# Every second group of a weight stream is issued by another engine's DMA queue

**Trace summary.** One profiled execution on the slowest core, in us unless ns is written; L12 is line 12 of the kernel. 1 busy time (PEld: TensorE's weight loads), 2 busy tenths in 40 slices (PEclk: granted clock), 3 DMA queues, 4 the chain that ended last, 5 costly groups with the idle time before them and its releaser, 6 DMA issues.

```text
span 794.4 us, 7409 instructions; the slowest of 8 cores (791.8 to 794.4 us)
## 1 busy us (share of the span) xinstructions
PE 521.3 (66%) x3160; PEld 238.6 (30%) x3160; DVE 214.6 (27%) x509; ACT 66.2 (8%) x171; POOL 48.3 (6%) x46
## 2 busy tenths in 40 slices
PE   2999988887985668656669967486666233323333
PEld 2866762333331323222247422123432000000000
DVE  3101000012101211111100010043587943444435
ACT  0000000002002210100000000001122100000001
POOL 1010000000000000000000000000032111122300
PEclk9999998998997987878789998777695555555555
DMA  8999999999999999999999999999999999999994
GB/s 259 345 339 337 343 326 344 347 345 344 343 349 338 341 342 353 347 351 341 344 352 340 347 339 344 345 347 342 344 340 344 340 347 334 349 342 351 343 342 148
DMA packets 20575, 267.24 MB, mean 336 GB/s; under 512 B 3302, under 2 KB 4155, under 8 KB 4800
## 3 DMA queue, kind: packets, MB, share of 16 engines
q1 hardware_dynamic: 14704, 198.96, 72.7%
q0 software_dynamic: 5264, 67.65, 24.7%
q10 hardware_dynamic: 576, 0.18, 0.1%
HBM read 266.50 MB, written 0.28 MB: 336 GB/s over the span
## 4 chain that ended last, share of the span: by engine, by line
DMA 67%; PE 28%; DVE 2%; ACT 1%; issue 1%; SPq 0%; DVEq 0%; POOLq 0%
DMA t_ring<-stream 42%; DMA t_ring<-peer_uv,t_experts 16%; PE big L586 9%; PE acc L551 8%; DMA t_ring<-peer_uv,t_last_rows 5%; DMA t_ring_flat<-stream 4%; PE big L599 4%; PE big L743 2%; PE big L900 1%; DVE t_ring L1370 1%; PE fold L540 1%; PE att L634 1%; PE att L854 0%; PE att L644 0%; PE att L676 0%
## 5 line engine op out<-in xcount | busy, mean ns | idle before, releaser
L900 PE MATMUL big<-t_ring,t_diag 128*32 128x512 f32 x256 | 62.4, 1060 | 116.6 <-DVE t_diag L1376 112.9
L551 PE MATMUL acc<-t_ring,t_x_own 128*32 128x512 f32 x528 | 74.6, 663 | 36.4 <-DMA t_ring<-stream 36.3
L1370 DVE CUSTOM_DVE_ANT_0 t_ring<-t_ring,t_x_rep 128x2048 f32<-128x2048 f32 x32 | 73.3, 2292 | 72.4 <-DMA t_ring<-peer_uv,t_experts 72.2
L1070 DVE STREAM_TRANSPOSE t_partial<-acc 128x512 f32<-128x512 f32 (+1 forms) x37 | 25.9, 700 | 226.7 <-PE acc L551 195.3
L1430 POOL DMA_INDIRECT t_ring<-peer_uv,t_experts x30 | 35.3, 1176 | 656.6 <-DVE t_experts L1343 538.3
L900 PEld LDWEIGHTS big<-t_ring,t_diag 128*32 128x32 f32 x256 | 6.8, 140 | 171.9 <-DVE t_diag L1376 164.2
L586 PE MATMUL big<-t_x_all,t_ring 128*128 128x256 f32 x224 | 53.0, 397 | 1.1 <-DMA t_ring<-stream 1.1
L586 PEld LDWEIGHTS big<-t_x_all,t_ring 128*128 128x128 f32 x224 | 44.0, 199 | 10.5 <-issue 2.6
L599 PE MATMUL big<-t_ring,t_x_all 128*128 128x512 f32 x96 | 45.3, 626 | 0.0
L551 PE MATMUL acc<-t_ring,t_o_nsa 128*32 128x512 f32 x128 | 22.3, 792 | 31.8 <-DMA t_ring<-stream 31.6
L551 PE MATMUL acc<-t_ring,t_y_sum 128*32 128x512 f32 x128 | 19.8, 731 | 23.5 <-DMA t_ring<-stream 22.6
(11 more groups left out here) (246 smaller groups left out, 463.3 us busy)
## 6 DMA issues: line engine op xcount, KB each, us to landing
t_ring<-stream SPq DMA_DIRECT2D x57, 2048.0 KB, 35.2
t_ring<-stream SPq DMA_DIRECT2D x13, 4096.0 KB, 33.8
t_ring<-stream SPq DMA_DIRECT2D x8, 1024.0 KB, 35.2
t_ring_mid<-stream SPq DMA_DIRECT2D x5, 1024.0 KB, 34.3
t_ring_flat<-stream SPq DMA_DIRECT2D x5, 1024.0 KB, 40.6
t_x_all<-x_all SPq DMA_DIRECT2D x1, 2048.0 KB, 11.4
t_mem_t<-mem_t SPq DMA_DIRECT2D x1, 2048.0 KB, 34.1
t_ring<-stream SPq DMA_DIRECT2D x1, 896.0 KB, 14.1
```

What stands on the lines that cost most here:

```text
L551: mm = pe.matmul(acc[lit(name) % 2][j * TOK:(j + 1) * TOK, :], tokens[:, GRP * m + j, :], w[:, j * 512:(j + 1) * 512], start=m == 0, stop= ...
L900: mm = pe.matmul(big[1][q * TOK:(q + 1) * TOK, :], diag[:, pair % 2, j, :], rows[:, q * 512:(q + 1) * 512], start=pair + j == 0, stop=pair ...
L1070: dve.transpose(partial[:, n % 2, 0:cols], acc[n % 2][:, 0:cols]).then_inc(acc_taken[n % 2], 1)
L1370: dve.tensor_tensor_reduce(rows, rows, x2_rep[:, :], 1.0, 0.0, ALU.mult, ALU.add, dots[:, pair, j:j + 1]).then_inc(dotted, 1)
```

**Timings so far.**

| what | value |
|---|---|
| time, median of 3 | 797.2 us |
| the profiled execution: time / span of its slowest core | 796.34 us / 794.4 us |
| TensorE matmul busy | 521.3 us (66%) |
| VectorE busy | 214.6 us (27%) |
| ScalarE busy, instructions | 66.2 us (8%), 171 |
| bytes read from HBM, mean rate | 266.50 MB, 336 GB/s |
| SyncE's and ScalarE's queue, bytes | 198.96 MB, 0.18 MB |
| chain that ended last: DMA / TensorE | 67% / 28% of the span |

**Task.**

```python
proj = x @ w_in
y_nsa = nsa_attention(proj[..., :OFF_NSA_KV], ...) @ w_branch_nsa
y_mla = mla_attention(proj[..., OFF_MLA_Q:OFF_MLA_KV], ...) @ w_branch_mla
mg = sigmoid(proj[..., OFF_MERGE:])                       # 2 gates of 2048
mix = (mg[0] * y_nsa + mg[1] * y_mla) @ w_mix_out
x = layer_norm(ALPHA * x + mix)
x = layer_norm(ALPHA * x + memory_attention(x, mem, ...))
x = layer_norm(ALPHA * x + peer_ffn(x, ...))              # 8 heads, 16 experts each
```

**Patch.** The schedule of slots stays as it is. Among the groups of the stream behind the last unit of `q1`, every second one is looked at; where there is a projection whose last unit comes at or after the one that must be done before the slots are free, and at least 8 units ahead of the group, ScalarE issues the group behind the fold of the earliest such projection. That is so for 20 groups between units 15 and 108. SyncE issues all others, in their old order.

```diff
+FOLDED_BY_ACT = [n for n in LAST if n[0] in "qanb" and n[1:] in ("0", "1", "2", "3")] + ["r0", "r1"]
+
+def issued_by_act():
+    issues, groups = {}, [u for u in sorted(WIDTH) if LAST["q1"] < u < WEIGHT_UNITS and u not in (MEM_FROM, LATE_FROM)]
+    for u in groups[::2]:
+        free = max(FREE_AFTER[u], FREE_AFTER[groups[max(groups.index(u) - 2, 0)]])
+        known = [n for n in FOLDED_BY_ACT if free <= LAST[n] <= u - 8]
+        if known:
+            issues.setdefault(min(known, key=LAST.get), []).append(u)
+    return issues
+
+ACT_ISSUES = issued_by_act()
+BY_ACT = {u for units in ACT_ISSUES.values() for u in units}
...
+        def load_units(eng, u):
+            wait_slot_free(eng, u)
+            floats = KD * SMALL if u == 0 else WIDTH[u] * UNIT
+            eng.dma_start(place_of_all(u)[:, 0:floats], a["stream"][:, u * UNIT:u * UNIT + floats]).then_inc(unit_in[SLOT[u]], 16)
...
-                if u in WIDTH:
-                    wait_slot_free(sp, u)
-                if u not in WIDTH:
-                    continue
-                floats = KD * SMALL if u == 0 else WIDTH[u] * UNIT
-                sp.dma_start(place_of_all(u)[:, 0:floats], a["stream"][:, u * UNIT:u * UNIT + floats]).then_inc(unit_in[SLOT[u]], 16)
+                if u in WIDTH and u not in BY_ACT:
+                    load_units(sp, u)
...
                 act.activation(dst, fold[n % 2][:, 0:cols], func, scale=scale).then_inc(fold_taken[n % 2], 1)
+                for u in ACT_ISSUES.get(name, ()):
+                    load_units(act, u)
```

**After the run.** Change in run time: +0.77%.

| | before | with the change |
|---|---|---|
| time, median | 797.01 us (796.02 to 799.79, 10 runs) | 803.39 us (799.13 to 806.02, 10 runs) |
| ratio, 95% interval | | 1.0077 [1.0058, 1.0097] |
| profiled execution: span of the slowest core | 794.4 us | 803.1 us |
| spans of all cores in it | 791.8 to 794.4 us | 794.9 to 803.1 us |
| bytes on SyncE's / ScalarE's queue | 198.96 / 0.18 MB | 155.96 / 43.17 MB |

The kernel became 0.8% slower.

The account below looks back on a forecast made before the run. Between about 80 and 400 us the DMA engines, busy 0.98 to 1.00, were taken to set the pace, not the issuing engine. On the path, removed 0 and added 0 from 797.2 us; predicted 798 us, range 791 to 806.

Parts of the forecast that it names:

- likeliest case: Whole kernel: time stays within 0.5% of before, chance 0.53; point forecast 798 us.
- The step that failed: Between about 80 and 400 us: ScalarE is busy at most 9.65 of 40 us, so the moved issues fit.
- The step that followed from it: On the path: 0 us; with 35 us queued, issues some units late should not let the DMA engines run dry.
- higher rate: Stream: two queues going from 343 to 349 GB/s over 280 us would give 5 us, about 792; faster by over 0.5%: 0.2.
- The overtaking: Shared DMA engines: ScalarE's group overtakes SyncE's queued ones, which land up to 6 us later per group; TensorE catches up.
- The slower way: Stream: reordering holds slots for units not needed yet, engines idle about 6 us: about 803 us; slower by over 0.5%: 0.27.

**Why the prediction was right in its range and wrong in its likeliest case.**

**The main cause.** ScalarE issued two of its 20 groups too late, those of units 19 and 23 (a unit is 1 MB of the weight stream; each of these groups brings two). They were tied to the copy with which ScalarE ends the projection q1, its fold. ScalarE comes to that fold only behind three other copies, the first of which waited 28.8 us for a transpose. The groups went out from 83.2 us on, where SyncE had sent them at 53.4 and 63.6 us. On the slowest core the stream fell to 303 GB/s between 80 and 100 us, from 345 GB/s before, TensorE waited 8.5 us for unit 19, and was behind the stream from there on. With q1's fold moved ahead of the three copies and nothing else changed, the two groups went out at 64.2 us and the kernel took 805.94 us against 805.92 us before on that chip, ratio 0.9995 [0.9984, 1.0005]; with the whole change as it is, the ratio was 1.0047 on the same chip and 1.0077 in the result.

**The step that failed.** The prediction said that ScalarE is busy at most 9.65 of 40 us, "so the issues fit". The share was right and the conclusion wrong. ScalarE was idle nearly all of the 29 us, but idle in a wait, and the issues stood behind that wait in its program: the third copy began at 83.19 us, the first of the two issues at 83.20 us. A busy share tells whether an engine has time, not when it gets to a line.

**The step that followed from it.** It counted 0 us on the path, since 35 us of queued transfers would cover "an issue some units late"; measured were 6.4 us. From 63 to 81 us neither SyncE nor ScalarE issued anything, and the time from issue to landing of SyncE's two-unit groups fell from 33.1 to 17.7 us: the cover was used up by the very issue that it was to cover.

**What held.** Bytes did not change (199.1 MB on the two queues together), and neither did the rate where the engines were full: from 200 to 240 us and from 280 to 320 us they moved 348 and 347 GB/s after, 349 and 348 GB/s before. The Trainium skill's page "DMA: Bandwidth & Descriptors", section "Issuing engines are not separate DMA queues", says that transfers started by several engines run and interleave on the same 16 DMA engines and that only issue time is saved; the trace agrees in that a second queue brought no higher rate. The overtaking was as described: with q1's fold first, ScalarE's two-unit groups landed in 18.2 us where SyncE's took 31.0 us, and TensorE waited 8.4 us for unit 13, which they had overtaken (6.2 us in the change as it is). The Trainium skill's page "DMA: Bandwidth & Descriptors", section "Queues, rings and completion order", says that each DMA engine takes turns between the queues that have work for it; these landing times agree. That the overtaking costs nothing was right too: in the kernel with q1's fold first this wait is the only one for the stream between 40 and 110 us, and nothing is lost.

**The slower way.** The prediction also priced a slower end, at 6 us and 803 us, and 803.39 us came. That was luck: the queue did drain, but not because reordering held slots for units that are not needed yet, as the prediction had it. With only the 16 later groups on ScalarE, the order was still changed for these 16, and the ratio was 0.9996; with units 41 and 44 given back to SyncE, and the two late groups left, it was 1.0053. What started the loss was the late issue, not the order.

**What made it larger.** The late groups do not make the whole loss by themselves. With only the first four of the 20 groups on ScalarE, the two late ones among them, the ratio was 1.0024 [1.0013, 1.0034]; with all 20 it was 1.0047 [1.0030, 1.0065], on another chip. The difference lies mostly in pairs of neighbouring cores that ran at a low mean clock (under 0.774 of full speed over the whole execution). With all 20 groups the slower core of such a pair took 807.9 us, of another pair 804.2 us; before the change 802.7 and 802.5 us, for there the stream was slower than TensorE even at that clock. With the first four alone it was 804.9 and 803.8 us, on a chip with 803.2 and 802.8 us before. In the traces a core of such a pair runs at a granted clock of 0.81 for a good part of the time between 90 and 250 us, where a heavy unit (128 x 2048 weights used on all 256 tokens) takes 8.62 us for 7.11 us, and with all 20 groups it has dry spells near 150 and 250 us (301 and 296 GB/s). So it seems that a TensorE at this clock, once behind, cannot catch up while later groups wait for its folds too; no run set the clock, so this is argued and not shown. The slowest core sets the time, so one such pair is enough.

The low clock alone is not enough. In the profiled execution of the result all eight cores ran at 0.81 from 140 to 160 us, and their spans lay between 794.9 and 803.1 us: the core of 794.9 us had waited 4.7 us for unit 19 and had 335 GB/s from 80 to 100 us, the one of 803.1 us 8.5 us and 303 GB/s. Nor do TensorE's waits for units 13 and 19 cause this clock: with the first four groups alone a core that had waited for both ran at full clock at 140 us, and with TensorE kept busy through these waits another ran at 0.81.

**What stays open.** Pairs at the low clock were 66 of 176 in the kernels with the two late groups, 43 of 252 in the kernels without them, the kernel before among these. The pairs of one execution are not independent and the chips differ, so whether being late brings the low clock isn't settled. Nor is it known which of the 16 later groups add to the loss (units 41 and 44 do not), nor why the ratio was 1.0077 in the result and 1.0047 in the later runs of the same kernel.

**What to carry to other kernels.**

Before an issue is moved to another engine, read that engine's program up to the line, not its busy share: the issue goes out when the slowest wait ahead of it is over. Compare its time with the moment when its buffer comes free, as the old issuer's rows show it. And judge a prefetch queue by its shortest moment: one group that is held back while nothing else can be issued empties a queue that looks deep on average, and behind that a consumer that was never the limit becomes it.

**What the runs showed of the hardware.**

The granted clock took a third value, 0.81, between its two levels (1.2 and 2.4 GHz) and held it over whole stretches of 20 us with TensorE busy all the time; a heavy unit took 8.62 us there, 7.11 us at full clock, 2.4 GHz. In the profiled execution of the result all eight cores had it from 140 to 160 us. In a later execution of the same kernel it came on one pair of cores: cores 0 and 1 had a mean of 0.755 and 0.761, the other six 0.780 to 0.788. There from 140 to 160 us, core 1 and then core 2:

```profile
140.00:160.00 20.00, 20.00 (x79) 7.33 (x69) 0.72 (x1) 0.28 (x1) 0.00 (x0) 0.81 0.90 301
140.00:160.00 20.00, 20.00 (x90) 7.49 (x88) 1.41 (x2) 0.99 (x3) 0.00 (x0) 1.00 1.00 338
```
